# First norm of a two-layer decoder behind x's load alone; last norm done token tile by token tile

## The chip, the cores and the metric

The kernel runs on one core of one Trainium2 chip. The metric is device time in microseconds (us). Beside it stands one profiled execution, whose span runs from its first instruction to its last, and whose own device time is given with it. Engines: PE is TensorE, PEld its weight loads, DVE is VectorE, ACT is ScalarE, POOL is GpSimd, SP is SyncE, which issues nearly all DMAs (SPq).

## The reference, cut to what matters

256 tokens of 1024 features, two layers, float32. What is computed, with the long bodies left out:

```python
def rms_norm(x, g):
    y = x * rsqrt(mean(x * x, axis=-1) + 1e-6)
    return y * g

for i in range(2):
    h = rms_norm(x, attn_norm[i])
    x = x + mixing_layer(h, ...)        # one input projection, dilated + sparse attention, output projection
    h = rms_norm(x, ffn_norm[i])
    x = x + hierarchical_moe(h, ...)    # router, 2 of 16 experts per token
    gate = sigmoid(rms_norm(x, ple_norm[i]) @ w_ple_gate[i])
    x = x + gate * (p[i] @ w_ple_proj[i])
return rms_norm(x, final_norm)
```

The change touches the very first `rms_norm`, the last one, and the clearing of buffers around the first norm of each layer.

## The kernel before, in words

The 256 tokens lie as two token tiles of 128 partitions: `x[:, t, :]` with t = 0, 1. Each engine has its own program, written out by hand; they meet in semaphores, which count up through both layers (`cum(l, name, n)` is the n-th count within layer l).

**Loads.** SP issues, in this order, x (`x_in_sem`), a table of constants `tab` (`table_sem`: identity for transposes, the exponent -0.5 for the norm, attention costs), `small` (`small_sem`: norm gains, biases, small weights of one layer), then six 2 MB weight pieces into a ring of six slots, with a table of cost parts after the first piece (lines 1341 to 1347). The first piece, `P_KCV`, is what the first projection matmuls need. All later pieces wait until PE has used up the piece before them in their slot.

**A norm at a layer's start** (`norm(0)`, lines 804 to 808 on ACT, 977 to 985 on DVE). ACT squares and sums token tile 1 (line 806, with a second short instruction that reads the accumulator), DVE does tile 0 (line 979). DVE scales both sums to mean squares (line 983), POOL raises them to the power -0.5 (line 949, `inverse_rms`), then DVE scales tile 0 (line 985) and ACT tile 1 (line 808) into `xn`. PE transposes 16 blocks of 128x128 (`turn`, line 429), ACT and DVE bring them out of PSUM times the norm's gain, which lies in `small` (`evac_turned`, lines 814 and 992), and PE starts the projection (`features`, line 445; `tokens`, line 452).

**Order around it before the change.** In layer 0 ACT and DVE wait for x and then for `small` ahead of `norm(0)`, and PE waits for `small` ahead of `turn`. ACT's first function comes after that wait, and its table load with it. POOL waits for `tab` before anything else, then clears `blk` (line 954), does the power, and clears the four halves of `kbz` and `kaz` (lines 962 and 964) beside DVE's and ACT's scaling. DVE clears three buffers at the start (lines 1382 to 1384).

**Experts.** In each layer 48 pieces of 2 MB of expert weights stream through the same ring.

**The end.** The last block of each layer makes four quarters of x in the order (t, half) = (0,0), (1,0), (0,1), (1,1): PE's gate matmuls, ACT's tanh (line 943), and two DVE instructions (lines 1332 and 1335). After the fourth quarter of layer 1 the final norm runs over both tiles: ACT squares tile 1 (line 1367), DVE tile 0 (line 1392), one rescaling (line 1396), one power on POOL (line 1376), two DVE instructions of 1024 columns that multiply by the inverse root and by the final gain `fgain` (line 1399), and two stores of 512 KB, each behind its tile (line 1353).

Of the kernel before, what the change touches and what calls it, by code (L numbers as in the profile page):

```python
# [10 lines left out]
ALU = mybir.AluOpType  # L11
# [3 lines left out]
P = 128  # L15
DEPTH, SEQ, D = 2, 256, 1024
TT = SEQ // P
# [139 lines left out]
def build_trunk(nc, x_in, small_in, parts_in, table_in, fgain_in, w_in, w_out, w_ck1, w_cv1,  # L157
                w_eg, w_eu, w_ed, w_pg, w_pp, out):
    ctx = ExitStack()
    with ctx:  # L160
# [123 lines left out]
        def sem(name):  # L284
# [16 lines left out]
            ple_q ple_z ple_th ple_x padded""".split()  # L301
# [4 lines left out]
        def cum(l, name, n):  # L306

            return PER_LAYER[name] * l + n
# [107 lines left out]
        def pe_layer(pe, l):  # L416
# [20 lines left out]

            pe.wait_ge(small_sem, 16 * l + 16)
            turn(0, xn)
# [355 lines left out]
        def act_layer(act, l):  # L795
# [6 lines left out]
            act.wait_ge(small_sem, 16 * l + 16)  # L802
# [14 lines left out]
            norm(0)  # L817
            evac_turned(0, 0)
# [127 lines left out]
        def pool_layer(pool, l):  # L946
            def inverse_rms(n):
                pool.wait_ge(s["ms_ready"], cum(l, "ms_ready", n + 1))
                nc.gpsimd.tensor_tensor(rstd[:], sq[:], tab[:, C_POW:C_POW + TT], ALU.pow
                                        ).then_inc(s["rstd_ready"], 1)  # L950

            if l:
                pool.wait_ge(s["ple_x"], cum(l - 1, "ple_x", 4))
            nc.gpsimd.memset(blk[:], 0.0).then_inc(s["blk_zero"], 1)
            pool.wait_ge(s["blk_zero"], cum(l, "blk_zero", 1))
            inverse_rms(0)
            pool.wait_ge(s["rstd_ready"], cum(l, "rstd_ready", 1))
            for q in range(2):
                lo = HD - q * HD
                if q:  # L960
                    pool.wait_ge(s["zeroed"], cum(l, "zeroed", 2))
                nc.gpsimd.memset(kbz[lo:lo + HD, :, :, q, :], 0.0).then_inc(s["zeroed"], 1)
                pool.wait_ge(s["zeroed"], cum(l, "zeroed", 2 * q + 1))
                nc.gpsimd.memset(kaz[lo:lo + HD, :, q, :], 0.0).then_inc(s["zeroed"], 1)

            pool.wait_ge(s["wo_out"], cum(l, "wo_out", 1))
            nc.gpsimd.memset(y[:, 0:512], 0.0).then_inc(s["y_act"], 1)
            nc.gpsimd.memset(y[:, 512:1024], 0.0).then_inc(s["y_dve"], 1)
            nc.gpsimd.memset(pickT[:], 0.0).then_inc(s["pickT_ready"], 1)
            inverse_rms(1)  # L970
            inverse_rms(2)


        def dve_layer(dve, l, c):
# [20 lines left out]
            if l:  # L995
                dve.wait_ge(s["ple_x"], cum(l - 1, "ple_x", 4))
            else:
                dve.wait_ge(x_in_sem, 16)
            dve.wait_ge(small_sem, 16 * l + 16)
            norm(0)  # L1000
# [97 lines left out]

            cost_c = tab[:, C_CC:C_CC + TT * HB * NC].rearrange("p (n c) -> p n c", c=NC)
# [228 lines left out]
            for n in range(4):  # L1328
# [7 lines left out]
                                       op1=ALU.add).then_inc(s["ple_x"], 1)  # L1336

        with nc.Block() as block:
            @block.sync
            def _(sp):  # L1340
# [10 lines left out]
                for t in range(TT):  # L1351
                    sp.wait_ge(s["xn_dve"], cum(DEPTH, "xn_dve", t + 1))
                    sp.dma_start(o[:, t, :], xn[:, t, :]).then_inc(out_sem, 16)
                sp.wait_ge(out_sem, 16 * TT)
# [7 lines left out]
            @block.scalar  # L1362
            def _(act):
                for l in range(DEPTH):
                    act_layer(act, l)
                act.wait_ge(s["ple_x"], cum(DEPTH, "ple_x", 0))
                nc.scalar.activation(xn[:, 1, :], x[:, 1, :], ACT.Square, accum_out=sq[:, 1:2]
                                     ).then_inc(s["sq_act"], 1)

            @block.gpsimd  # L1370
            def _(pool):
                pool.wait_ge(table_sem, 16)
                for l in range(DEPTH):
                    pool_layer(pool, l)
                pool.wait_ge(s["ms_ready"], cum(DEPTH, "ms_ready", 1))
                nc.gpsimd.tensor_tensor(rstd[:], sq[:], tab[:, C_POW:C_POW + TT], ALU.pow
                                        ).then_inc(s["rstd_ready"], 1)

            @block.vector
            def _(dve):  # L1380
# [3 lines left out]
                V.memset(kcbd[:], 0.0).then_inc(s["padded"], 1)  # L1384
                dve.wait_ge(s["padded"], 3)
                dve.wait_ge(table_sem, 16)
                c = Chain(dve, s["chain_dve"])
                for l in range(DEPTH):
                    dve_layer(dve, l, c)
                dve.wait_ge(fgain_sem, 16)  # L1390
                dve.wait_ge(s["ple_x"], cum(DEPTH, "ple_x", 0))
                c.add(V.tensor_tensor_reduce(xn[:, 0, :], x[:, 0, :], x[:, 0, :], 1.0, 0.0, ALU.mult, ALU.add,
                                             sq[:, 0:1]))
                c.wait()
                dve.wait_ge(s["sq_act"], cum(DEPTH, "sq_act", 1))
                V.tensor_scalar(sq[:], sq[:], 1.0 / D, EPS, ALU.mult, ALU.add).then_inc(s["ms_ready"], 1)
                dve.wait_ge(s["rstd_ready"], cum(DEPTH, "rstd_ready", 1))
                for t in range(TT):
                    V.scalar_tensor_tensor(out=xn[:, t, :], in0=x[:, t, :], scalar=rstd[:, t:t + 1], in1=fgain,
                                           op0=ALU.mult, op1=ALU.mult).then_inc(s["xn_dve"], 1)  # L1400
# [58 lines left out]
```

## Time and profile before

| what | value |
|---|---|
| device time, median of 3 runs | 931.54 us (931.52 to 932.62) |
| device time of the profiled execution | 933.56 us |
| its span, first to last instruction | 931.8 us |
| PE busy | 868.2 us, 93% of the span |
| DVE busy | 282.5 us, 30% |
| ACT busy | 145.1 us, 16% |
| POOL busy | 17.9 us, 2% |
| share of PE in the chain that ended last | 85% |
| DMA rate while expert weights stream | about 428 GB/s |

The page cuts the span into 40 slices of 23.3 us. PE's digits and the bytes moved are:

```
PE   3999999789999999999979999996999999999895
PEclk9999999979999999999989999997999999999998
DMA  9785206419999999996124922172699999999301
```

Each digit is a share in tenths (9 is 90% or more). PE is full nearly everywhere; the first slice has a 3 and the last a 5. The clock row is the share of full speed that was granted to TensorE (1.00 is 2.4 GHz, 0.50 is 1.2 GHz).

### The profile page before, as it was taken

What the parts mean: (1) busy time and instruction counts of PE and PEld (TensorE: products, weight loads), DVE (VectorE), ACT (ScalarE), POOL (GpSimd) and SP (SyncE); (2) the same over time, 40 slices, a digit from 0 to 9 for tenths busy, and PEclk for the clock granted to TensorE, in tenths of its full rate; (3) what the DMA queues carried; (4) which work ended last, traced back from release to release, by engine and by line L of the source; (5) the groups of instructions that cost most, each with busy time, mean ns of one, the idle gap of its engine ahead of it and who ended that gap; (6) DMA issues with size and microseconds to landing.
All of it is one profiled execution on the core that took longest, in us unless ns stands there. A gap on an engine that the chain in (4) does not pass through costs nothing.

```text
span 931.8 us, 10893 instructions
## 1 busy us (share of the span) xinstructions
PE 868.2 (93%) x4192; PEld 479.4 (51%) x4192; DVE 282.5 (30%) x860; ACT 145.1 (16%) x395; POOL 17.9 (2%) x27
## 2 busy tenths in 40 slices
PE   3999999789999999999979999996999999999895
PEld 3887574354444344434468856644443444434342
DVE  2311482233222233222130118605212332222322
ACT  2020381100000000001111007601000000000011
POOL 2000000000000000000020000000000000000000
PEclk9999999979999999999989999997999999999998
DMA  9785206419999999996124922172699999999301
GB/s 379 314 318 219 95 1 239 168 58 392 430 428 429 428 429 428 429 426 267 74 91 181 358 94 91 30 287 90 263 392 423 434 428 428 429 428 428 155 1 45
DMA packets 18882, 256.87 MB, mean 276 GB/s; under 512 B 2080, under 2 KB 2080, under 8 KB 3232
## 3 DMA queue, kind: packets, MB, share of 16 engines
q1 hardware_dynamic: 17984, 245.93, 63.8%
q10 hardware_dynamic: 864, 10.49, 2.8%
q8 instruction: 22, 0.36, 0.2%
q14 instruction: 12, 0.10, 0.0%
HBM read 255.36 MB, written 1.05 MB: 275 GB/s over the span
## 4 chain that ended last, share of the span: by engine, by line
PE 85%; DVE 5%; issue 5%; DMA 3%; ACT 2%; POOL 0%; SPq 0%; DVEq 0%; POOLq 0%; ACTq 0%
PE ps L690 23%; PE ps L452 14%; PE ps L445 12%; PE ps L723 11%; PE ps L653 7%; PE ps L663 6%; DMA ring<-w_expert_up_dram 2%; PE ps L554 2%; PE ps L563 1%; PE ps L553 1%; PE ps L761 1%; PE ps L588 1%; PE ps L429 1%; PE ps L486 1%; ACT hT L814 1%
## 5 line engine op out<-in xcount | busy, mean ns | idle before, releaser
L690 PE MATMUL ps<-ring,work 128*64 128x512 f32 x960 | 209.3, 592 | 2.8 <-DVE work L1237 2.1
L452 PE MATMUL ps<-ring,hT 128*128 128x512 f32 (+2 forms) x448 | 155.1, 505 | 1.4 <-ACT hT L875 1.4
L690 PEld LDWEIGHTS ps<-ring,work 128*64 128x64 f32 x960 | 71.6, 137 | 136.8 <-issue 136.8
L452 PEld LDWEIGHTS ps<-ring,hT 128*128 128x128 f32 x448 | 76.4, 190 | 76.9 <-issue 74.6
L445 PE MATMUL ps<-hT,ring 128*128 128x256 f32 x512 | 113.7, 384 | 2.0 <-ACT hT L814 2.0
L723 PE MATMUL ps<-ring,work 128*64 128x512 f32 x512 | 113.4, 595 | 0.0
L445 PEld LDWEIGHTS ps<-hT,ring 128*128 128x128 f32 x512 | 98.1, 193 | 17.0 <-ACT hT L814 2.8
L723 PEld LDWEIGHTS ps<-ring,work 128*64 128x64 f32 x512 | 35.4, 137 | 66.7 <-issue 66.7
L653 PEld LDWEIGHTS ps<-work,xn 128*128 128x128 f32 x512 | 63.3, 205 | 12.1 <-issue 11.4
L663 PE MATMUL ps<-work 128*128 128x512 f32 x144 | 65.7, 596 | 3.4 <-DVE work L1284 2.0
L653 PE MATMUL ps<-work,xn 128*128 128x128 f32 x512 | 66.3, 291 | 0.6 <-DVE work L1221 0.6
L1247 DVE TENSOR_TENSOR x<-x,ps 128x512 f32<-128x512 f32 x72 | 49.5, 687 | 24.0 <-PE ps L663 24.0
L864 ACT ACTIVATE work<-work 128x128 f32<-128x128 f32 x96 | 42.5, 446 | 23.5 <-DVE work L1076 23.5
L1284 DVE COPY work<-ps 128x512 f32<-128x512 f32 x16 | 11.1, 693 | 105.4 <-PE ps L723 105.4
L663 PEld LDWEIGHTS ps<-work 128*128 128x128 f32 x144 | 25.7, 189 | 32.2 <-issue 30.4
L1279 DVE TENSOR_TENSOR work<-work,ps 128x512 f32<-128x512 f32 x16 | 11.0, 690 | 91.1 <-PE ps L690 91.1
L1275 DVE SCALAR_TENSOR_TENSOR work<-work,ps 128x512 f32<-128x512 f32 x16 | 11.0, 690 | 89.9 <-ACT work L909 89.9
L429 PE MATMUL ps<-tab,xn 128*128 128x128 f32 x64 | 12.7, 380 | 27.2 <-DVE xn L985 27.2
L911 ACT ACTIVATE work<-ps 128x512 f32<-128x512 f32 x16 | 9.6, 598 | 166.2 <-PE ps L671 166.2
L1237 DVE TENSOR_TENSOR work<-ps,small 128x512 f32<-128x512 f32 x32 | 22.2, 693 | 38.3 <-PE ps L653 38.3
L1090 DVE TENSOR_SCALAR work<-work 128x128 f32<-128x128 f32 x96 | 30.2, 357 | 1.7
L554 PE MATMUL ps<-work 128*128 128x256 f32 x96 | 28.7, 380 | 0.0
(166 smaller groups left out, 564.2 us busy)
## 6 DMA issues: line engine op xcount, KB each, us to landing
ring<-w_expert_up_dram SPq DMA_DIRECT2D x32, 2048.0 KB, 16.1
ring<-w_expert_down_dram SPq DMA_DIRECT2D x32, 2048.0 KB, 12.0
ring<-w_expert_gate_dram SPq DMA_DIRECT2D x28, 2048.0 KB, 13.6
ring<-w_in_dram SPq DMA_DIRECT2D x10, 2048.0 KB, 9.7
ring<-w_out_dram SPq DMA_DIRECT2D x4, 2048.0 KB, 8.8
work<-w_expert_gate_dram ACTq DMA_DIRECT2D x4, 2048.0 KB, 9.7
ring<-w_ple_gate_dram SPq DMA_DIRECT2D x4, 2048.0 KB, 15.3
ring<-w_cmp_k_dram SPq DMA_DIRECT2D x2, 2048.0 KB, 14.8
```

Of the source, the lines that this page charges most:

```text
L429: m = nc.tensor.transpose(ps[:, k // 2, at:at + P], src[:, t, k * P:(k + 1) * P], ident)
L445: m = mm(ps[:, bank, c:c + SEQ], w[:, k, col:col + P], hT[:, k, :], start=(k == 0), stop=(k == KT - 1))
L452: m = mm(ps[:, bank, c:c + n], hT[:, k, t * P:(t + 1) * P], w[:, k, col:col + n], start=(k == 0), stop=(k == KT - 1))
L554: mm(ps[:, b, P:3 * P], q[:, P:SEQ], k[:, :], start=True, stop=True).then_inc(s["score"], 1)
L653: m = mm(ps[:, 2 + k // 4, (k % 4) * P:(k % 4 + 1) * P], xn[:, t, k * P:(k + 1) * P], pick[:, t, :], start=(t == 0), stop=(t == 1))
L663: mm(ps[:, SCATTER_BANKS[n], :], pickT[:, t, :], y[:, half * 512:(half + 1) * 512], start=True, stop=True).then_inc(s["scattered"], 1)
L690: m = mm(ps[a * CAP:(a + 1) * CAP, b, :], xg[:, k, a * CAP:(a + 1) * CAP], w2[a][:, k, :], start=(k == 0), stop=(k == KT - 1))
L723: m = mm(ps[a * CAP:(a + 1) * CAP, 5 + half, :], actT[:, f, a * CAP:(a + 1) * CAP], w2[a][:, f, half * 512:(half + 1) * 512], start=(f == ...
L864: A(pr[:, j % BUF_W, c:c + n], cost[:, j % BUF_S, c:c + n], ACT.Exp, scale=-1.0, bias=low[:, j, t:t + 1], accum_out=den[:, j, t:t + 1]).th ...
L1090: ins = V.tensor_scalar(pr[:, j % BUF_W, lo:lo + n], pr[:, j % BUF_W, lo:lo + n], wgt[:, j, t:t + 1], *two, *((ALU.mult,) if kind == "a" e ...
L1237: V.tensor_tensor(xg[:, b * 4:b * 4 + 4, :], ps[:, 2 + b, :].rearrange("p (k n) -> p k n", k=4), gain(1, b * 4, 4).unsqueeze(2).to_broadca ...
L1247: V.tensor_tensor(xs, xs, ps[:, (7, 2, 3, 4)[n], :], ALU.add).then_inc(s["added"], 1)
```

## The change

At the start of layer 0, ACT and DVE wait for x alone ahead of the norm; the wait for `small` stands behind it, and on PE behind the transposes. DVE and POOL no longer wait for `tab` first: DVE does so before it first uses the attention costs, POOL before its power. POOL clears `blk`, `kbz` and `kaz` of layer 0 before the power; in layer 1 the clears of `kbz` and `kaz` wait for DVE's scaled tile (`xn_dve`). The buffer `kcbd` is cleared by an ACT Square of zeros, which is ACT's first function and stands before its wait for x. At the end a new function, `last_norm`, is called behind each quarter of x: squares and sum of the quarter, product of the quarter with `fgain`; after a tile's second quarter its mean square, its power on POOL, and its scaling in place. Of tile 1 DVE scales the first 512 columns and ACT the others. There are three stores: tile 0 whole, and tile 1 in halves.

```diff
-            pe.wait_ge(small_sem, 16 * l + 16)
             turn(0, xn)
+            pe.wait_ge(small_sem, 16 * l + 16)
             turned_in(0)
...
                 act.wait_ge(x_in_sem, 16)
-            act.wait_ge(small_sem, 16 * l + 16)
...
             norm(0)
+            act.wait_ge(small_sem, 16 * l + 16)
             evac_turned(0, 0)
...
             if l:
                 pool.wait_ge(s["ple_x"], cum(l - 1, "ple_x", 4))
-            nc.gpsimd.memset(blk[:], 0.0).then_inc(s["blk_zero"], 1)
...
+                clear_blocks()
+                inverse_rms(0)
+                pool.wait_ge(s["rstd_ready"], cum(l, "rstd_ready", 1))
+                pool.wait_ge(s["xn_dve"], cum(l, "xn_dve", 1))
+                clear_keys()
+            else:
+                clear_blocks()
+                clear_keys()
+                pool.wait_ge(s["zeroed"], cum(l, "zeroed", 4))
+                pool.wait_ge(table_sem, 16)
+                inverse_rms(0)
...
+        def last_norm(dve, t, half):
+            V = nc.vector
+            at = slice(half * 512, (half + 1) * 512)
+            V.tensor_tensor_reduce(y[:, at], x[:, t, at], x[:, t, at], 1.0 / D, 0.0, ALU.mult, ALU.add,
+                                   fsq[:, half, t:t + 1]).then_inc(s["fin_half"], 1)
+            if half:
+                dve.wait_ge(s["fin_half"], 2 * half + t + 1)
+                V.tensor_scalar(fms[:, t:t + 1], fsq[:, 1, t:t + 1], fsq[:, 0, t:t + 1], EPS, ALU.add, ALU.add
+                                ).then_inc(s["fin_sum"], 1)
+            if t == 0 and half == 0:
+                dve.wait_ge(fgain_sem, 16)
+            V.tensor_tensor(xn[:, t, at], x[:, t, at], fgain[:, at], ALU.mult).then_inc(s["fin_x"], 1)
+            if half:
+                dve.wait_ge(s["fin_x"], 2 * half + t + 1)
+                dve.wait_ge(s["fin_rstd"], t + 1)
+                n = 512 if t == TT - 1 else D
+                V.tensor_scalar(xn[:, t, 0:n], xn[:, t, 0:n], frstd[:, t:t + 1], None, ALU.mult
+                                ).then_inc(s["fin_dve"], 1)
...
             else:
                 dve.wait_ge(x_in_sem, 16)
+            norm(0)
             dve.wait_ge(small_sem, 16 * l + 16)
-            norm(0)
...
+                if l == DEPTH - 1:
+                    dve.wait_ge(s["ple_x"], cum(l, "ple_x", n + 1))
+                    last_norm(dve, t, half)
...
+                sp.wait_ge(s["fin_dve"], 1)
+                sp.dma_start(o[:, 0, :], xn[:, 0, :]).then_inc(out_sem, 16)
+                sp.wait_ge(s["fin_dve"], 2)
+                sp.dma_start(o[:, 1, 0:512], xn[:, 1, 0:512]).then_inc(out_sem, 16)
+                sp.wait_ge(s["fin_act"], 1)
+                sp.dma_start(o[:, 1, 512:D], xn[:, 1, 512:D]).then_inc(out_sem, 16)
...
+                act.wait_ge(s["padded"], 2)
+                nc.scalar.activation(kcbd[:].rearrange("p g n -> p (g n)"), vbd[:, 0, 0:P], ACT.Square
+                                     ).then_inc(s["padded"], 1)
...
+                act.wait_ge(s["fin_x"], 4)
+                act.wait_ge(s["fin_rstd"], TT)
+                nc.scalar.activation(xn[:, 1, 512:D], xn[:, 1, 512:D], ACT.Copy, scale=frstd[:, 1:2]
+                                     ).then_inc(s["fin_act"], 1)
...
+                for t in range(TT):
+                    pool.wait_ge(s["fin_sum"], t + 1)
+                    nc.gpsimd.tensor_tensor(frstd[:, t:t + 1], fms[:, t:t + 1], tab[:, C_POW:C_POW + 1], ALU.pow
+                                            ).then_inc(s["fin_rstd"], 1)
...
-                V.memset(kcbd[:], 0.0).then_inc(s["padded"], 1)
-                dve.wait_ge(s["padded"], 3)
-                dve.wait_ge(table_sem, 16)
+                dve.wait_ge(s["padded"], 2)
```

## Rows read from the trace of the kernel before

**Rows 1.** Timeline, 0 to 32 us: start, length, engine, line, operation, count, [idle before].

```profile
0.75 0.44 SPq L1341 DMA_DIRECT2D x<-x_rows_dram  x1
...
2.21 0.61 SPq L336 DMA_DIRECT2D ring<-w_in_dram  x1
...
6.74 0.95 POOL L954 MEMSET work<- 128x1024 f32 x1 [6.29 <-DMA tab<-tables_dram]
8.13 1.28 ACT L806 ACT_TABLE_LOAD   x1 [8.13 <-DMA small<-small_dram]
8.23 1.23 DVE L979 CUSTOM_DVE_ANT_0 xn<-x 128x1024 f32<-128x1024 f32 x1 [6.14 <-DMA small<-small_dram]
...
10.99 0.69 POOL L949 TENSOR_TENSOR rstd<-sq,tab 128x2 f32<-128x2 f32 x1 [3.30 <-DVE sq L983]
...
11.72 1.52 DVE L985 TENSOR_SCALAR xn<-x,rstd 128x1024 f32<-128x1024 f32 x1 [0.88 <-POOL rstd L949]
...
13.39 3.65 PE L429 MATMUL ps<-tab,xn 128*128 128x128 f32 x16 [13.39 <-DVE xn L985]
...
18.05 12.43 PE L445 MATMUL ps<-hT,ring 128*128 128x256 f32 x48 [1.02 <-ACT hT L814]
```

**Rows 2.** DMA issues of x and first weight piece: queue, size, us from issue to landing.

```profile
x<-x_rows_dram SPq DMA_DIRECT2D x1, 1024.0 KB, 5.0
...
ring<-w_in_dram SPq DMA_DIRECT2D x1, 2048.0 KB, 10.8
```

**Rows 3.** Timeline, start of layer 1.

```profile
467.45 1.23 DVE L979 CUSTOM_DVE_ANT_0 xn<-x 128x1024 f32<-128x1024 f32 x1
467.48 0.95 POOL L954 MEMSET work<- 128x1024 f32 x1 [30.11 <-DVE x L1335]
...
469.76 1.52 DVE L985 TENSOR_SCALAR xn<-x,rstd 128x1024 f32<-128x1024 f32 x1 [0.87 <-POOL rstd L949]
...
471.43 3.65 PE L429 MATMUL ps<-tab,xn 128*128 128x128 f32 x16 [6.19 <-DVE xn L985]
...
476.10 10.60 PE L445 MATMUL ps<-hT,ring 128*128 128x256 f32 x48 [1.02 <-ACT hT L814]
```

**Rows 4.** Line 985 alone: its four executions, ns min/median/max, first and last start.

```profile
L985 DVE TENSOR_SCALAR xn<-x,rstd x4: 752/1136/1519, 11.7 to 633.8; 128x1024 f32<-128x1024 f32 x4
```

**Rows 5.** Timeline, second norm of layer 1: the same 16 transposes.

```profile
634.64 1.97 PE L429 MATMUL ps<-tab,xn 128*128 128x128 f32 x16 [3.82 <-DVE xn L985]
```

**Rows 6.** Timeline, 922 us to the end.

```profile
922.33 0.69 DVE L1332 SCALAR_TENSOR_TENSOR work<-work,ps 128x512 f32<-128x512 f32 x1 [5.45 <-ACT work L943]
923.06 0.69 DVE L1335 SCALAR_TENSOR_TENSOR x<-work,x 128x512 f32<-128x512 f32 x1
...
923.89 1.23 DVE L1392 CUSTOM_DVE_ANT_0 xn<-x 128x1024 f32<-128x1024 f32 x1
...
925.16 0.17 DVE L1396 TENSOR_SCALAR sq<-sq 128x2 f32<-128x2 f32 x1
...
926.13 2.48 DVE L1399 SCALAR_TENSOR_TENSOR xn<-x,rstd,ring 128x1024 f32<-128x1024 f32 x2 [0.80 <-POOL rstd L1376]
927.45 1.54 SPq L1353 DMA_DIRECT2D out_dram<-xn  x2
```

**Rows 7.** DMA issues of the last stretch: the two stores.

```profile
out_dram<-xn SPq DMA_DIRECT2D x2, 512.0 KB, 2.7
```

**Rows 8.** Costliest groups on the page: a 512-column ACT copy out of PSUM.

```profile
L911 ACT ACTIVATE work<-ps 128x512 f32<-128x512 f32 x16 | 9.6, 598 | 166.2 <-PE ps L671 166.2
```

**Rows 9.** Busy time by stretch, PE alone: us, busy (count), granted clock, DMA share, GB/s.

```profile
21.00:22.00 1.00, 1.00 (x4) 1.00 0.69 295
22.00:23.00 1.00, 1.00 (x7) 1.00 1.23 524
...
475.00:476.00 1.00, 0.08 (x1) 0.63 0.00 0
```

**Rows 10.** Waits of the SP queue: issuing line and releaser, us in total, times, longest.

```profile
SPq L387 <- PE ps L690: 206.4, 28, 29.4
```

More of the change, by code:

```diff
@@ L300, in build_trunk @@
             scattered added
-            ple_q ple_z ple_th ple_x padded""".split()
+            ple_q ple_z ple_th ple_x padded fin_half fin_sum fin_rstd fin_x fin_dve fin_act""".split()
         s = {n: sem("l_" + n) for n in names}
@@ L435, in turned_in @@
                 pe.wait_ge(s["hT_dve"], cum(l, "hT_dve", KT // 2 * (event + 1)))
+            turn(0, xn)
             pe.wait_ge(small_sem, 16 * l + 16)
-            turn(0, xn)
             turned_in(0)
@@ L950, in inverse_rms, with clear_blocks, clear_keys @@
                                         ).then_inc(s["rstd_ready"], 1)
+            def clear_blocks():
+                nc.gpsimd.memset(blk[:], 0.0).then_inc(s["blk_zero"], 1)
+                pool.wait_ge(s["blk_zero"], cum(l, "blk_zero", 1))
+            def clear_keys():
+                for q in range(2):
+                    lo = HD - q * HD
+                    if q:
+                        pool.wait_ge(s["zeroed"], cum(l, "zeroed", 2))
+                    nc.gpsimd.memset(kbz[lo:lo + HD, :, :, q, :], 0.0).then_inc(s["zeroed"], 1)
+                    pool.wait_ge(s["zeroed"], cum(l, "zeroed", 2 * q + 1))
+                    nc.gpsimd.memset(kaz[lo:lo + HD, :, q, :], 0.0).then_inc(s["zeroed"], 1)
             if l:
                 pool.wait_ge(s["ple_x"], cum(l - 1, "ple_x", 4))
-            nc.gpsimd.memset(blk[:], 0.0).then_inc(s["blk_zero"], 1)
[L955 to L964, printed above, removed]
+                clear_blocks()
[9 more added lines that the diff above has]
+                inverse_rms(0)
             pool.wait_ge(s["wo_out"], cum(l, "wo_out", 1))
@@ L971, in pool_layer @@
             inverse_rms(2)
+        fsq = work[:, pr_at:pr_at + 2 * TT].rearrange("p (h t) -> p h t", h=2)
+        fms = work[:, pr_at + 2 * TT:pr_at + 3 * TT]
+        frstd = work[:, pr_at + 3 * TT:pr_at + 4 * TT]
+        def last_norm(dve, t, half):
[16 more added lines that the diff above has]
+                                ).then_inc(s["fin_dve"], 1)
         def dve_layer(dve, l, c):
@@ L1097, in evac_out @@
                               ).then_inc(s["oT_dve"], 1)
+            dve.wait_ge(table_sem, 16)
             cost_c = tab[:, C_CC:C_CC + TT * HB * NC].rearrange("p (n c) -> p n c", c=NC)
@@ L1350, in _ @@
                 o = out.rearrange("(t p) d -> p t d", p=P)
[L1351 to L1354, printed above, removed]
+                sp.wait_ge(s["fin_dve"], 1)
[4 more added lines that the diff above has]
+                sp.dma_start(o[:, 1, 512:D], xn[:, 1, 512:D]).then_inc(out_sem, 16)
+                sp.wait_ge(out_sem, 16 * 3)
             @block.tensor
@@ L1363, in _ @@
             def _(act):
+                act.wait_ge(s["padded"], 2)
+                nc.scalar.activation(kcbd[:].rearrange("p g n -> p (g n)"), vbd[:, 0, 0:P], ACT.Square
+                                     ).then_inc(s["padded"], 1)
                 for l in range(DEPTH):
                     act_layer(act, l)
-                act.wait_ge(s["ple_x"], cum(DEPTH, "ple_x", 0))
-                nc.scalar.activation(xn[:, 1, :], x[:, 1, :], ACT.Square, accum_out=sq[:, 1:2]
-                                     ).then_inc(s["sq_act"], 1)
+                act.wait_ge(s["fin_x"], 4)
+                act.wait_ge(s["fin_rstd"], TT)
+                nc.scalar.activation(xn[:, 1, 512:D], xn[:, 1, 512:D], ACT.Copy, scale=frstd[:, 1:2]
+                                     ).then_inc(s["fin_act"], 1)
             @block.gpsimd
             def _(pool):
-                pool.wait_ge(table_sem, 16)
                 for l in range(DEPTH):
                     pool_layer(pool, l)
-                pool.wait_ge(s["ms_ready"], cum(DEPTH, "ms_ready", 1))
-                nc.gpsimd.tensor_tensor(rstd[:], sq[:], tab[:, C_POW:C_POW + TT], ALU.pow
-                                        ).then_inc(s["rstd_ready"], 1)
+                for t in range(TT):
+                    pool.wait_ge(s["fin_sum"], t + 1)
+                    nc.gpsimd.tensor_tensor(frstd[:, t:t + 1], fms[:, t:t + 1], tab[:, C_POW:C_POW + 1], ALU.pow
+                                            ).then_inc(s["fin_rstd"], 1)
             @block.vector
@@ L1389, in _ @@
                     dve_layer(dve, l, c)
[L1390 to L1400, printed above, removed]
 def kernel(x, p, attn_norm, w_in, w_out, w_cmp_k1, w_cmp_k2, w_cmp_v1, w_cmp_v2, cmp_pos,
```

## The prediction

> **What bounds the kernel now.** I began with the page's table of engines and its 40 slices: PE is busy 93% of the span, and only the first and the last slice are mostly empty of matmuls. So what the change does must show at the two ends, and at the start of layer 1, where PE also stands still. I then read the timeline of these three places, the landing times of the DMAs, the clock by stretches, and the waits of the SP queue.
>
> At the start PE does nothing until 13.39 us and then waits once more, until 18.05 [rows 1]. The norm in front of it begins at 8.23, when `small` has landed, though it needs only x; x was issued at 0.75 and landed 5.0 later, at 5.75 [rows 1, 2]. On ACT a table load of 1.28 us stands between the landing and the squares. DVE's sum starts at 8.23 and its scaling at 11.72, 3.49 later [rows 1]; in layer 1, with no table load, the same two are 2.31 apart (467.45 to 469.76) [rows 3]. The scaling itself takes 1.52 in both layers' first norms [rows 1, 3] and 0.75 where POOL clears nothing [rows 4], so POOL's clears cost it 0.77 there.
>
> At the end PE is done when the last quarter of x is made, 923.06 + 0.69 = 923.75. Then come in sequence a sum of 1.27, 0.97 for rescaling and power, two scalings of 1.24, and a second store issued at about 928.64 (two issues in the 1.54 from 927.45) [rows 6], which lands 2.7 later [rows 7], at 931.34, with 0.46 more to the end of the span.
>
> **The start.** I take 0.15 us from x's landing to DVE's first instruction (ACT and DVE started 0.10 apart on `small` [rows 1]): 5.90 instead of 8.23. Add 2.31 [rows 3]: the scaling starts at 8.21. It takes 0.75 [rows 4], as POOL's clears are then over: 8.96. PE followed the scaling's end by 0.15 in both layers [rows 1, 3]: the transposes start at 9.11 instead of 13.39. That is **4.28 us**: 2.33 from x, 1.18 from the table load, 0.77 from the clears.
>
> What lies under it:
> - ACT's table load and a small Square run behind DVE's two clears, from about 2 us, 1.28 and under 1: done by 4.3, 1.4 before x. Without that cover the load's 1.28 comes back.
> - POOL now has five clears in front of its power. Nothing shows its start without the wait for `tab`; I take about 0.9. Each is priced at the 0.95 of the `blk` clear [rows 3], 4.8 in all, end about 6; held back by DVE's clears, at most 1 more. The power is due about 7.4 (5.90 + 2.31 less its 0.69 and the hand-overs [rows 1]), and `tab` lands at 6.74 [rows 1]. Cost 0; each us beyond the 0.4 to 1.4 of slack would cost one.
> - The moved wait for `small` stands in front of the first copies out of PSUM on ACT and DVE and of the projection on PE. These come no sooner than 11.4, and `small` is there at about 8.1. Cost 0. No DMA is moved on SP.
> - The next thing late is the weights. The projection starts 4.66 behind the first transpose (18.05 - 13.39), so at 13.77; its piece lands at 2.21 + 10.8 = 13.01 [rows 1, 2]. Only 0.76 is left, which is enough. If it landed later than that, PE would wait for it.
>
> Behind that, everything is tied to PE: the expert loads on SP waited mainly for PE's slots (206.4 us in 28 waits for line 690 alone) [rows 10], so the streams start earlier by the same amount.
>
> **Layer 1.** The clears of the keys now start when the scaling is over, so it should take 0.75 as in rows 4: **0.77 us**. They end some 4 us later, beside the transposes, and their first reader comes after several projections; behind them POOL has nothing until the output projection. Cost 0.
>
> **The end.** Three of four quarters are normalised while PE works: DVE had 5.45 us idle before the last quarter [rows 6], and the most that is put there (sum, mean, product, power, scaling of 1024 columns) is about 0.7 + 0.2 + 0.7 + 0.75 + 0.75, some 3.3 with hand-overs. Cost 0, and tile 0's store leaves early. Beyond 5.45 the last quarter would be late.
>
> After 923.75: DVE's sum of 512 columns starts at 923.85. 512 columns less are worth 0.55 (1.24 against 0.69 [rows 6]), so the mean starts 1.27 - 0.55 = 0.72 later, at 924.57; the product runs from 924.76 to 925.45. If POOL's power runs beside it, the scaling can start 0.97 after the mean [rows 6], at 925.54. If DVE's product holds the power back, it starts at 925.5 and the scaling at 926.2. No row has a power beside a DVE product. Two rows stand near: DVE's scaling was held to twice its time beside POOL's clear [rows 1, 4], while the sum beside a clear took its usual 1.23, and the clear its 0.95 [rows 3]. The power reads buffers, as the held scaling does and a clear doesn't, so I take it as held; the ends are 0 and 0.7.
>
> The Trainium skill ("SBUF — State Buffer", Who interferes with whom) says that a DVE instruction with two inputs in SBUF contends with a GpSimd instruction that reads SBUF and not with one that only writes. The undisturbed sum beside the clear [rows 3] agrees with the second half. By this rule the sum is the one with the power held, 924.7; without it, 924.0.
>
> Held, DVE scales 512 columns in about 0.4 (half of 0.75), to 926.6, and ACT its half in 0.60 [rows 8], to 926.8. SP issues the first half at 926.7 and the second at 927.1 (0.35 for an issue). A store of 256 KB lands within 2.7 [rows 7] and at best within 2.1, if half the bytes save half of the 1.2 us that 512 KB take at the page's 428 GB/s; I take 2.4, giving 929.5 against 931.34: **1.84 us**, with ends at 1.5 and 2.9 (power free, 2.1).
>
> **TensorE's clock.** The change also moves when the clock rises. In layer 0 matmuls came at the lower rate until about 22 us (4 a us, then 7 [rows 9]; the column reads 1.00 in both), 8.7 after the first transpose; the first 48 took 12.43. In layer 1 the clock rose at 475.7 (0.63 over that us [rows 9]), 4.3 after the first transpose, and the 48 took 10.60 [rows 3]. So a layer's start is worth up to 1.83 either way, and transposes at full clock 3.65 - 1.97 = 1.68 more [rows 3, 5]. The same two stages may exchange their luck; I put this at zero, with ends of -1.83 in layer 0 and +1.83 in layer 1. The Trainium skill ("TensorE: Matmul & The Clock Gate", Part 4: PE-mode transpose) says that transposes don't bring the full clock. Rows 9 disagree: in layer 1 it rose behind transposes alone, ahead of the first projection at 476.10. By the rule, later starts would all be like layer 0's, 1.83 dearer in layer 1.
>
> **Sum.** 4.28 + 0.77 + 1.84 = 6.89. From the profiled execution's span, 931.8 becomes 924.9, and its own time 933.56 becomes 926.7. That execution is 2.02 above the median of 931.54, which may be the profiler or the clock; taken from the median: **924.7 us**.
>
> **The rivals.**
> - The power isn't held (0.17): 924.0. For it speaks the sum that ran undisturbed beside POOL.
> - The clock rises early in layer 0 (0.17): 924.7 - 1.83 = 922.9. For it: layer 0 was the unlucky one. Against: its pause of about 1 us between transposes and projection stays.
> - The clock rises late in layer 1 (0.13): 924.7 + 1.83 = 926.5. For it: its stretch of transposes starts at another moment.
> - The gains at both layers' starts are swallowed by expert streaming, as DMA runs at 428 GB/s throughout it (0.03): only the end remains, 931.54 - 1.84 = 929.7. Against it, rows 10: the stream begins when PE lets it.
> - Slower (0.03): the clock stays at the lower level through the first 48 projection matmuls of both layers, because PE's early transposes are now followed by a pause for weights. At half rate 48 take about twice layer 1's 10.60, 21.2: 8.8 more in layer 0 and 10.6 in layer 1, so 924.7 + 19.4 = 944.1. It decides from 6.89 / (1 - 1/2), about 14 us of further low clock. Against it: the clock rose within 8.7 us of the first transposes both times.
> - The change doesn't do what it says where POOL's clears overrun (five at 1.5, as the held scaling, end at 8.4): then 1 us of the start is lost, 925.7; this is in the range, inside the forecast's chance.
>
> **How the numbers follow.** The forecast has 0.47. A measurement of this kernel can tell about 0.2%, 1.9 us, from no change. Faster by more than that are the forecast and the first three rivals, 0.94; the swallowed gain lies at the border, 0.03 for no change; slower 0.03. The range: downwards the early clock, with part of the free power, 921.8; upwards the late clock and a store at its slow end, 927.0.
>
> **What would show it.** In the changed profile: DVE's first sum at 5.9, its scaling at 8.2 and 0.75 long in both layers; transposes at 9.1; the projection at 13.8 with the weights landed before it; the power of tile 1 behind DVE's product, not beside it; the last store issued about 3.3 us after the last quarter instead of 4.9. The prediction is wrong if PE's first projection waits for a DMA, if POOL's clears run beyond 7.4, or if the clock's low stretches grow by more than 4 us.

## The result and the profile after

The changed kernel took 927.81 us (median of 6 runs, 925.40 to 929.92). The kernel before took 933.95, the median of its three runs shown ahead of the prediction (931.52 to 932.62) and three more (935.28 to 936.52). The ratio is 0.9936, 95% interval 0.991 to 0.9961. The forecast ratio was 924.7/931.54 = 0.9927, which lies inside that interval; the forecast time and its upper end, 927.0, do not hold the measured one. Over all runs of this study the kernel before has a mean of 933.97 (70 runs, 930.36 to 937.33), the changed one 928.49 (21 runs, 925.40 to 930.35): 5.5 us less, give or take 0.7, where 6.9 were forecast.

The profiled execution of the changed kernel has a span of 928.1 against 931.8, only 3.7 less. Its timeline at the start (start, length, engine, line, operation, count, [idle before and what ended it]), to be laid beside [rows 1]:

```profile
0.74 0.95 POOL L954 MEMSET work<- 128x1024 f32 x1 [0.29 <-POOLq L1487]
...
0.75 1.28 ACT L1409 ACT_TABLE_LOAD   x1 [0.75 <-PEq L1487]
...
4.76 0.94 POOL L964 MEMSET work<- 64x1024 f32 x1
...
5.91 1.22 DVE L1016 CUSTOM_DVE_ANT_0 xn<-x 128x1024 f32<-128x1024 f32 x1 [3.96 <-DMA x<-x_rows_dram]
...
7.52 0.70 POOL L950 TENSOR_TENSOR rstd<-sq,tab 128x2 f32<-128x2 f32 x1 [1.82 <-DVE sq L1020]
...
8.26 0.75 DVE L1022 TENSOR_SCALAR xn<-x,rstd 128x1024 f32<-128x1024 f32 x1 [0.92 <-POOL rstd L950]
...
9.16 3.65 PE L429 MATMUL ps<-tab,xn 128*128 128x128 f32 x16 [9.16 <-DVE xn L1022]
...
14.02 12.53 PE L445 MATMUL ps<-hT,ring 128*128 128x256 f32 x48 [1.22 <-DVE hT L1029]
```

Every instruction of the norm stands where it was forecast: the sum at 5.91, the scaling at 8.26 and 0.75 long, the transposes at 9.16, 4.23 earlier. POOL's five clears end at 5.70, well ahead of the power. The table load runs at 0.75. The projection starts 4.03 earlier, not 4.23: its pause behind the transposes has grown from 1.02 to 1.22.

The same timeline at the start of layer 1, beside [rows 3]:

```profile
466.10 0.75 DVE L1022 TENSOR_SCALAR xn<-x,rstd 128x1024 f32<-128x1024 f32 x1 [0.87 <-POOL rstd L950]
...
466.90 3.68 PE L429 MATMUL ps<-tab,xn 128*128 128x128 f32 x16 [5.33 <-DVE xn L1022]
...
471.75 12.36 PE L445 MATMUL ps<-hT,ring 128*128 128x256 f32 x48 [1.17 <-DVE hT L1029]
```

The scaling is 0.75 here too, and PE is idle 5.33 before the transposes instead of 6.19. But the 48 projection matmuls take 12.36 where they took 10.60: here the clock came back later. Busy time by stretch, PE alone (us, busy and count, granted clock, DMA share, GB/s), shows it, beside the last of [rows 9]:

```profile
475.00:476.00 1.00, 1.00 (x6) 0.84 0.00 0
...
634.00:635.00 1.00, 1.00 (x7) 0.50 0.90 385
```

In layer 1 the clock rises during 475 to 476, when the projection has run for over 3 us; and at 634, in the transposes of layer 1's second norm, it is at 1.2 GHz, where the kernel before had 2.4 [rows 5]. These two places cost this execution 1.8 and 1.2 us.

The end, beside [rows 6, 7]; the last two rows are DMA issues (size, us from issue to landing):

```profile
921.72 0.69 DVE L1373 SCALAR_TENSOR_TENSOR x<-work,x 128x512 f32<-128x512 f32 x1
922.45 0.69 DVE L995 CUSTOM_DVE_ANT_0 work<-x 128x512 f32<-128x512 f32 x1
...
923.18 0.21 DVE L999 TENSOR_SCALAR work<-work 128x1 f32<-128x1 f32 x1
923.31 0.68 DVE L1003 TENSOR_TENSOR xn<-x,ring 128x512 f32<-128x512 f32 x1
923.48 0.93 POOL L1424 TENSOR_TENSOR work<-work,tab 128x1 f32<-128x1 f32 x1 [5.94 <-DVE work L999]
924.50 0.72 ACT L1415 ACTIVATE xn<-xn,work 128x512 f32<-128x512 f32 x1 [3.53 <-POOL work L1424]
924.51 0.49 DVE L1008 TENSOR_SCALAR xn<-xn,work 128x512 f32<-128x512 f32 x1 [0.52 <-POOL work L1424]
...
925.41 0.43 SPq L1397 DMA_DIRECT2D out_dram<-xn  x1
```

```profile
out_dram<-xn SPq DMA_DIRECT2D x1, 256.0 KB, 2.1
out_dram<-xn SPq DMA_DIRECT2D x1, 256.0 KB, 2.3
```

From the end of the last quarter (922.41) to the end of the span it is now 5.69 us, where it was 931.8 - 923.75 = 8.05: 2.36 less. The power, of one column now, takes 0.93 beside DVE's product, against 0.69 for two columns with nothing on DVE beside it [rows 1]. It runs beside the product and ends 0.42 behind it.

### The profile page after: what moved, and what is told of

Same layout as the page of the kernel before. It is cut to its first block, busy times and chain, and to the rows that moved or that the text cites. A ratio compares the mean times of both kernels' runs of the same rounds, so it can differ in the third digit from the quotient of the medians.

```text
span 928.1 us, 10910 instructions
## 1 busy us (share of the span) xinstructions
PE 871.9 (94%) x4192; PEld 482.5 (52%) x4192; DVE 283.5 (31%) x870; ACT 145.2 (16%) x395; POOL 18.2 (2%) x28
## 4 chain that ended last, share of the span: by engine, by line
PE 86%; DMA 5%; DVE 5%; issue 2%; ACT 1%; POOL 0%; POOLq 0%; SPq 0%; DVEq 0%; ACTq 0%
PE ps L690 22%; PE ps L452 16%; PE ps L445 12%; PE ps L723 11%; PE ps L653 6%; PE ps L663 6%; DMA ring<-w_expert_up_dram 5%; PE ps L554 2%; PE ps L761 2%; PE ps L563 1%; PE ps L553 1%; PE ps L588 1%; PE ps L429 1%; PE ps L486 1%; DVE work L1113 1%
```

## Cutting the traces at PE's landmarks

To see where the rest of the gain went, I cut each trace at the first matmul of each stage (first transposes, projection, end of its first 48, second norm, router, first expert pair, last block) and added the stretches in three groups. "Steps" are the start up to the first transposes, both attention stages, the last blocks, the idle stretch in front of layer 1, and all from the last gate matmuls to the end. "Clock" are the stretches in which the granted clock is low for part of the time: transposes and first 48 matmuls of each layer, second norms, routers with the first gather. "Streams" are the two expert stages. All in us, worked out from the starts in PE's timeline; the last column is the span.

| trace | steps | clock | streams | span |
|---|---|---|---|---|
| before | 398.63 | 69.01 | 464.16 | 931.8 |
| look_b1 (before again) | 398.69 | 72.22 | 464.19 | 935.1 |
| look_b2 (before again) | 398.67 | 69.47 | 464.66 | 932.8 |
| after | 391.40 | 72.65 | 464.05 | 928.1 |
| r_after (after again) | 391.30 | 72.61 | 464.39 | 928.3 |
| r_after2 (after again) | 391.41 | 69.62 | 464.47 | 925.5 |
| look_a1 (after again) | 391.52 | 69.51 | 464.17 | 925.2 |
| look_a2 (after again) | 391.28 | 72.62 | 463.60 | 927.5 |

The steps agree within 0.25 us among traces of one kernel and differ by 7.3 between the kernels: 4.3 at the start, 0.9 in front of layer 1 and 2.3 at the end, less 0.1 in each attention stage (148.1 us before, 148.2 after), whose cause is open. The streams have the same mean (464.3 and 464.1). The clock column moves by 3 us from execution to execution of the same kernel; its means are 70.2 before and 71.4 after, of which 0.4 is the longer pause in two layers. The other 0.8 can't be told from nothing, with three and five traces.

## The experiments

**The changed kernel again, four times, and the kernel before again, twice.** No edit.

> The changed kernel once more, unchanged. Its first profiled execution lost 3.1 us of the gain in two stretches: the first 48 projection matmuls of layer 1 took 12.36 us instead of 10.59, and the transposes of layer 1's second norm ran at 1.2 GHz (the end of that stage moved from 2.5 us ahead to 1.1 us ahead). Theory A (the clock's phase differs from execution to execution, and nothing in the program took the 3.1 us): in this new trace the engines' steps at both ends have the same lengths (first DVE sum at 5.9, transposes at 9.1 to 9.2, span end 5.7 after the last quarter), but the low-clock stretches at the four places (two layer starts, two second norms) fall otherwise, and the span differs from 928.1 by up to 3 us with it. Rival B (the change itself makes layer 1 start at a low clock, always): again 12.3 to 12.5 for the 48 matmuls of layer 1 and again about 928.

> The kernel before, unchanged, for another trace. Cut at PE's landmarks, two traces of the changed kernel agree within 0.3 us in every stretch except those in which the clock is low for part of the time (first 48 projection matmuls of a layer 10.4 to 12.4, second norm 3.3 to 4.6, router and gather 11.5 to 15.6) and the expert streams (231.2 to 233.0). Theory A (luck of the clock): this trace of the kernel before has 12.3 or 10.4 in either layer, and layer 1 not always at 10.4. Rival B (the kernel before always has 10.4 in layer 1, and the changed one always 12.3): 10.4 in layer 1 again.

> The changed kernel, unchanged, for another trace. Theory A: layer 1's 48 matmuls take 10.4 to 12.4, not the same as in its two traces so far. Rival B: 12.2 to 12.4 again.

> The kernel before once more; as for the first such look. With four or five traces of either kind, the sum of the stretches that hang on the clock (two layer starts, two sets of 48, two second norms, two routers) should have about the same mean in both kernels by theory A, and be 2 us or more larger in the changed kernel by rival B.

> The changed kernel once more, for a fourth trace; theory A: other values in layer 1 than 12.2 to 12.4 in at least one of the two looks; rival B: the same again.

> The changed kernel, unchanged, as the reference of this job: by its 15 runs so far 928.6 on the mean, against 934.0 for the kernel before (42 runs).

r_after took 929.43 (7 runs, 927.81 to 930.35; ratio 0.9947, 0.9929 to 0.9966) and r_after2 928.53 (6 runs; 0.9949, 0.9932 to 0.9966). The four single executions took 936.93 and 934.58 (look_b1 and look_b2, the kernel before), 927.01 and 929.29 (look_a1 and look_a2, the changed one). r_after's trace alone spoke for rival B: 12.44 and 12.40 for the 48 matmuls. The later traces speak against it. The first 48 projection matmuls of both layers, timeline of the kernel before again (look_b1):

```profile
18.15 12.90 PE L445 MATMUL ps<-hT,ring 128*128 128x256 f32 x48 [1.02 <-ACT hT L814]
...
477.88 10.60 PE L445 MATMUL ps<-hT,ring 128*128 128x256 f32 x48 [1.02 <-ACT hT L814]
```

the kernel before once more (look_b2):

```profile
18.09 10.60 PE L445 MATMUL ps<-hT,ring 128*128 128x256 f32 x48 [1.01 <-ACT hT L814]
...
474.54 12.47 PE L445 MATMUL ps<-hT,ring 128*128 128x256 f32 x48 [1.02 <-ACT hT L814]
```

and the changed kernel (look_a1):

```profile
14.07 10.60 PE L445 MATMUL ps<-hT,ring 128*128 128x256 f32 x48 [1.55 <-DVE hT L1029]
...
470.19 10.60 PE L445 MATMUL ps<-hT,ring 128*128 128x256 f32 x48 [1.17 <-DVE hT L1029]
```

Either kernel can have either length in either layer, with the same instructions in the same order. look_a2 was long in both layers again; r_after2 was short in both, and so were start_only and late_product (below), which differ from the changed kernel only at the end. Of the seven traces with this start three were long in layer 1, of the three of the kernel before one. So the traces do not show that the mean differs: the changed kernel's clock column is 1.2 larger, where rival B gave 2 or more.

The timed runs leave 1.4 us: the steps' 7.3, less 0.4 for the pause, are 6.9, and 5.5 were measured. As steps and streams stay level, what remains is the clock; that is by exclusion and not shown. The mean granted clock is 0.977 in the timed runs of both kernels, but it can't decide: traces with 69.5 and with 72.6 in the clock column (look_a1, after) both have 0.977.

**The start alone.** The changed kernel with the last norm and the stores of the kernel before.

```diff
-                if l == DEPTH - 1:
-                    dve.wait_ge(s["ple_x"], cum(l, "ple_x", n + 1))
-                    last_norm(dve, t, half)
...
+                for t in range(TT):
+                    sp.wait_ge(s["xn_dve"], cum(DEPTH, "xn_dve", t + 1))
+                    sp.dma_start(o[:, t, :], xn[:, t, :]).then_inc(out_sem, 16)
```

> The changed kernel with the end of the kernel before (one norm over both tiles, two stores). Theory A: span end 8.05 us after the last quarter as before; 2.4 us slower than the changed kernel on the mean, with up to 3 us either way from the clock. Rival (the end hides nothing, as the stores set it): within 1 us of the changed kernel, and in the trace 6 us or less from the last quarter to the end.

931.20 (12 runs, 927.20 to 932.51; ratio 0.9968, 0.9955 to 0.9982), 1.8 slower in the median than r_after in the same job (1.3 on the mean), with spreads too wide to tell that from the 2.4 expected. In the trace the last quarter is done at 917.38 and the span ends at 925.4, 8.0 later, as in the kernel before: the end's share of the gain, 2.3 to 2.4, goes with the last norm and the stores, and the stores don't hide it.

**The clock held up.** Both kernels with matmuls that nobody reads in PE's idle stretches.

```diff
+                pe.wait_ge(s["padded"], 2)
+                zeros = vbd[:].rearrange("p g n -> p (g n)")
+                for _ in range(4):                       # 6 in the kernel before
+                    nc.tensor.matmul(ps[:, 7, :], zeros[:, 0:P], zeros, start=True, stop=True)
...
+            if l:
+                pe.wait_ge(s["ple_th"], cum(l - 1, "ple_th", 1))
+                fill(5, 0, tab)
             turn(0, xn)
...
+            fill(4, 0, tab)
             turn(1, xn)
...
             m.then_inc(s["routed"], 1)
+            fill(2, 7, tab)
```

> The kernel before, with matmuls that nobody reads put into PE's idle stretches (6 of zeros at the start, 5 ahead of layer 1's first transposes, 4 ahead of each second norm's, 2 in the router), so that the clock does not fall there. Theory A: the transposes of all four norms take about 2.0 us, the first 48 matmuls 10.4 to 10.6 in both layers, the gathers behind the routers 3.84; the kernel is 8 to 11 us faster than before, and its executions lie within about 1.5 us of each other. Rival C (the spread of the executions comes from the expert streams or from the chip, not from the clock): also faster, but spread over 4 us as the unpinned ones.

> The changed kernel with the same fillers (4 at the start, as it starts sooner). Theory A: faster than the kernel before with fillers by the full sum of what the trace shows at both ends: 4.2 (start) + 0.8 (layer 1's scaling) + 2.4 (end) = 7.4 us, between 6.6 and 8.2. Rival B (something besides the clock eats half): 3.5 to 4.5 us between the two pinned kernels.

pin_before: 929.10 (12 runs, 925.39 to 931.96), 4.7 faster than the kernel before instead of 8 to 11, and spread over 6.6 us; pin_after: 920.35 (5 runs, 919.57 to 921.40; ratio 0.9853, 0.9831 to 0.9875). The medians differ by 8.8, above the forecast of 6.6 to 8.2; the means, 928.6 and 920.5, by 8.1. The pair was not alike: the fillers of pin_before ended at about 9.6, the granted clock was 0.50 from 13.3 on, and its transposes took 3.50. What pin_after showed is the next limit. Its transposes ran at full clock, and the projection waited for its weights (the second line holds the first 24 of the 48 matmuls):

```profile
9.16 1.95 PE L433 MATMUL ps<-tab,xn 128*128 128x128 f32 x16 [0.80 <-DVE xn L1031]
13.15 7.11 PE L452 MATMUL ps<-hT,ring 128*128 128x256 f32 x24 [2.04 <-DMA ring<-w_in_dram]
```

Behind this wait the granted clock fell to 0.50 as well, and the 48 took 12.29.

**The same, better covered.** 9 matmuls at the start of the kernel before, and short ones behind each set of transposes and between the router's steps.

```diff
+            fill(2 if l else 4, 7, tab, 256)             # layer 0 of the kernel before: 2
             turned_in(0)
...
+            fill(1, 7, tab)
             turned_in(1)
...
             m.then_inc(s["counted"], 1)
+            fill(1, 7, tab, 256)
```

> The kernel before with more fillers: 9 of zeros at the start (they end shortly before the first transposes at 13.4), one behind each set of transposes, and shorter ones between the router's steps. In the first kernel of this kind the 6 at the start ended at 9.6, the clock fell at 13.4 and rose at 16.7, and its executions spread over 6.6 us (925.4 to 932.0). Theory A (all of that spread is the clock): transposes 1.95 us and 48 projection matmuls 10.6 in both layers, gathers 3.84, no low clock while PE works, executions within 2 us of each other, about 925. Rival C (the spread has another cause): spread over 4 us as before.

> The changed kernel with the same fillers (4 at the start). With transposes at full clock the first projection was ready before its weights and waited for their DMA until 13.15. Theory A: its start moves against the pinned kernel before by 16.3 - 13.15 = 3.2 us only (the weights take the place of the norm), layer 1 by 0.8, the end by 2.4, so 6.4 us faster than the kernel before with these fillers, between 5.6 and 7.2. Rival B (the change loses half of its gain somewhere besides the clock): 3 to 4.5.

pin2_before: 927.21 (5 runs, 925.77 to 927.65). pin2_after: 920.50 (4 runs, 919.23 to 922.62; ratio 0.9852, 0.983 to 0.9873). Their medians differ by 6.7 and their means by 6.1, where theory A gave 6.4 and rival B 3 to 4.5. The 48 matmuls, first of pin2_before, then of pin2_after:

```profile
16.67 10.60 PE L453 MATMUL ps<-hT,ring 128*128 128x256 f32 x48 [0.50 <-ACT hT L827]
```

```profile
13.10 10.60 PE L453 MATMUL ps<-hT,ring 128*128 128x256 f32 x48 [0.29 <-DMA ring<-w_in_dram]
```

With the clock the same in both, the projection moves by 3.57, as weights that land at 13.0 take the norm's place; with 0.84 in layer 1 and 2.30 at the end that is 6.71, less 0.1 in each attention stage. So with the clock held in both kernels no half of the gain is missing; nine runs do not settle the last us. The spread of pin2_before is 1.9 us, where pin_before's was 6.6; pin2_after's is 3.4.

Not all went as expected. Both kernels with these fillers lose about 4 us at the end of layer 0's experts (that stream takes 235.2 and 236.1, where it takes 231 to 233 in the eight traces above): PE stood 3.39 us there in pin2_before and 4.25 in pin2_after for nothing that the profile shows. Why is open. The two profiled executions differ by only 4.6 (spans of 925.4 and 920.8), as the changed one lost some 2 us more there and right behind it.

**The clears beside the scaling again**, on pin2_after:

```diff
...
+            clear_blocks()
+            if l == 0:
+                pool.wait_ge(table_sem, 16)
+            inverse_rms(0)
+            pool.wait_ge(s["rstd_ready"], cum(l, "rstd_ready", 1))
+            clear_keys()
```

> The changed kernel with the fillers, and POOL clears kbz and kaz beside the scaling again, in both layers. Theory: DVE's scaling takes 1.52 instead of 0.75 us in both layers' first norms; in layer 0 this costs 0 to 0.2, as the weights land at 13.0 anyway; in layer 1 it costs 0.77. In all 0.8 us slower than the changed kernel with the fillers. Rival (the clears beside the scaling cost both layers): 1.5.

922.31 (4 runs, 920.97 to 922.92), 1.8 over pin2_after, but the ranges overlap and the two profiled executions stand the other way round (919.2 and 920.8). The trace tells more: DVE's scaling takes 1.52 again in both layers; layer 1's is

```profile
464.47 1.52 DVE L1031 TENSOR_SCALAR xn<-x,rstd 128x1024 f32<-128x1024 f32 x1 [0.87 <-POOL rstd L963]
```

and the first matmul of the projection comes 0.11 later in layer 0 and the first transposes of layer 1 0.76 later relative to what is before them: 0.87 in all, near the theory's 0.8. The timing leaves it open.

**The table load behind x again**, on pin2_after: ACT's Square of zeros left out, `kcbd` cleared by DVE, and 5 matmuls at the start instead of 4.

```diff
-                act.wait_ge(s["padded"], 2)
-                nc.scalar.activation(kcbd[:].rearrange("p g n -> p (g n)"), vbd[:, 0, 0:P], ACT.Square
-                                     ).then_inc(s["padded"], 1)
...
+                V.memset(kcbd[:], 0.0).then_inc(s["padded"], 1)
```

> The changed kernel with the fillers (5 at the start), and the function table loaded behind x's landing again (kcbd cleared by DVE as before). Theory: the norm is 1.2 us later (transposes at 10.3 instead of 9.15), but the first projection, which waited for its weights until 13.15, is at about 13.3: 0.2 us slower than the changed kernel with the fillers. Rival (the weights do not bind): 1.2 us slower.

919.98 (4 runs), no slower than pin2_after, for another reason than either theory's. ACT's timeline:

```profile
0.74 1.28 ACT L818 ACT_TABLE_LOAD   x1 [0.74 <-PEq L1502]
5.67 1.06 ACT L818 ACTIVATE xn<-x 128x1024 f32<-128x1024 f32 x1 [3.64 <-DMA x<-x_rows_dram]
```

The load did not go back. In the kernel before, ACT's first function had two waits in front of it, and the load began at 8.13, released by `small` [rows 1]. With the wait for x alone in front, the load runs at 0.74 and only the function waits. So the 1.18 us came with the moved wait, and the Square of zeros brings nothing at the start.

**PE's pause behind the transposes.** On the changed kernel: two short matmuls in it (fill_gap), or the wait for `small` put between the token tiles' transposes (wait_mid); then the first edit on both kernels in one job (gap_before, gap_after).

```diff
+            for _ in range(2):
+                mm(ps[:, 7, 0:256], tab[:, 0:P], tab[:, 0:256], start=True, stop=True)
             turned_in(0)
```

> The changed kernel with two short matmuls (256 columns) that nobody reads in PE's pause between the first transposes and the first projection of each layer; no other filler. Theory D (PE's pause behind the transposes is what keeps the clock low there): the 48 projection matmuls take 10.4 to 10.6 in both layers, and the mean falls by 2 to 4 us against the changed kernel. Rival (chance of the execution, the pause has no part in it): 12.2 to 12.4 as often as before, mean within 0.7 us of the changed kernel.

> The changed kernel with PE's wait for small between the two token tiles' transposes instead of behind them. By both theories the stretch from the first transpose to the first projection goes back from 4.86 to 4.66 in both layers, 0.4 us in all. Theory E (the growth of the pause from 1.02 to 1.22 costs 1.4 us of clock on the mean): 1.5 to 2 us faster than the changed kernel. Rival (it doesn't): 0.2 to 0.6 faster, which these runs hardly tell from nothing.

> The kernel before with the two short matmuls that nobody reads in PE's pause behind the first transposes of each layer. Theory (the change is worth 7.3 us and the pause costs both kernels clock, the changed one more): mean about 932, 1 to 2.5 us faster than the kernel before, and 6.5 to 8 slower than gap_after. Rival (the missing part of the gain is lost elsewhere): 5 to 6 slower than gap_after.

> The changed kernel with the same two matmuls, as in fill_gap (924.8 on the mean of six). Theory: 924 to 925.5 again, 48 projection matmuls 10.4 to 10.6 in both layers.

fill_gap: 924.57 (6 runs, mean 924.8; ratio 0.9909, 0.9894 to 0.9925), against 928.53 of the changed kernel in that job (mean 928.3). gap_after: 924.44 (6 runs; 0.9908, 0.9879 to 0.9936). Both layers of gap_after ran their 48 at full clock:

```profile
13.73 10.60 PE L447 MATMUL ps<-hT,ring 128*128 128x256 f32 x48
```

```profile
468.63 10.60 PE L447 MATMUL ps<-hT,ring 128*128 128x256 f32 x48 [0.30 <-issue]
```

So in the changed kernel this pause does cost clock, 3.5 us on the mean (925.0 over the 12 runs of both against 928.5). wait_mid brought the stretch in front of the projection back to 4.66 and 4.70 from 4.86, as forecast, but its time, 928.20 (6 runs, 925.36 to 929.72), can't be told from the changed kernel's; theory E's 1.5 to 2 us do not show. And gap_before was a miss: 933.97 (12 runs, mean 934.1; ratio 1.000, 0.9984 to 1.0016), no faster than the kernel before. In its layer 1 the fillers ran at the low clock and pushed the projection back:

```profile
472.28 1.91 PE L441 MATMUL ps<-tab 128*128 128x256 f32 x4
473.99 10.89 PE L447 MATMUL ps<-hT,ring 128*128 128x256 f32 x48
```

With the pause filled the kernels differ by 8.8 on the mean in that job (934.1 and 925.3), more than the 7.3 of the steps. gap_before's one trace had its 48 short in both layers too, so it does not show why filling the pause serves the changed kernel and not the one before. That stays open. The pair speaks for the view that the changed kernel lost clock at this pause, without proving it.

**The product behind the power.**

```diff
+            if half:
+                dve.wait_ge(s["fin_rstd"], t + 1)
             V.tensor_tensor(xn[:, t, at], x[:, t, at], fgain[:, at], ALU.mult).then_inc(s["fin_x"], 1)
             if half:
                 dve.wait_ge(s["fin_x"], 2 * half + t + 1)
-                dve.wait_ge(s["fin_rstd"], t + 1)
```

> The changed kernel, but in the last norm the product with fgain of a tile's second quarter waits for POOL's power, so that no DVE instruction runs beside the power. In the changed kernel the power took 0.92 to 0.93 beside the product, and the end came 5.69 behind the last quarter. Theory (the product holds the power back): the power takes 0.69 as in the kernel before, and the end comes 0.3 to 0.5 later, since the product's 0.69 now stands behind it. Rival (a power of one column takes 0.92 in any case): 0.92 again, and the end 0.6 to 0.8 later.

```profile
917.63 0.55 POOL L1425 TENSOR_TENSOR work<-work,tab 128x1 f32<-128x1 f32 x1 [6.32 <-DVE work L999]
918.22 0.69 DVE L1005 TENSOR_TENSOR xn<-x,ring 128x512 f32<-128x512 f32 x1 [0.67 <-POOL work L1425]
```

Alone, the power of one column takes 0.55, not 0.93: the product beside it costs it 0.38. The end comes 0.34 later, so the order of the change is the better one. (One execution, 924.39, with the 48 matmuls short in both layers.)

## Why the prediction was wrong where it was, step by step

- **The start**, forecast 4.28: 4.23 in the profiled execution, 4.3 over the traces. x's landing, the norm's 2.31, the scaling's 0.75 and POOL's clears all held. The table load was counted right and explained wrongly: it needed no other function in front, as pin2_table shows.
- **The moved wait for `small`**, forecast 0: 0.2 in each layer on PE, the pause of 1.02 that became 1.22; wait_mid gives it back. Another 0.1 in each attention stage was in no term.
- **The weights as the next limit**: right. They landed before the projection at the low clock (14.02), and bound it at 13.1 once the transposes were at full clock.
- **Layer 1**, forecast 0.77: 0.86 in the stretch in front of its transposes.
- **The end**, forecast 1.84, with ends at 1.5 and 2.9: 2.36. The power was held, but by 0.38 and not by the 0.7 taken. It ran beside the product, where the prediction wanted it behind, and the last store was issued 3.0 behind the last quarter, not 3.3. The Trainium skill ("SBUF — State Buffer", Who interferes with whom) says that a DVE instruction with two SBUF inputs contends with a GpSimd instruction that reads SBUF; the trace agrees, 0.55 alone and 0.93 beside the product. Stores of 256 KB landed in 2.1 and 2.3.
- **Sum**, forecast 6.89: 7.3 in the steps of eight traces, less 0.4 for the pause, is 6.9. That it comes so near is in part luck: the end brought 0.5 more than its term, and the pause and the attention stages, which had none, cost 0.6.
- **The base**, "taken from the median": this is the step that failed, and the larger error, 2.4 us. The three runs of the kernel before had 931.54 in the middle, where 70 runs have a mean of 933.97 and lie between 930.4 and 937.3. Three runs do not fix such a level to 0.2%. With 933.97 as the base the sum gives 927.1, beside 927.81 and 928.5 measured; from the profiled execution's own time it gave 926.7. The range of 921.8 to 927.0 was built round the wrong level.
- **The clock**, "I put this at zero": the second step that missed, by 1.4 us on the mean (5.5 measured against 6.9). What took this 1.4 is not shown; the clock is what steps and streams leave over. In the profiled execution the clock took 3.0. The rival "late in layer 1" had the price, 1.83 against 1.77, and a chance of 0.13; three of the five traces of the changed kernel paid it in layer 1, but so did one of the three of the kernel before. Both errors point the same way.
- **The rivals**: the streams swallowed nothing (464.3 and 464.1), POOL's clears did not overrun, and nothing made it slower. Of the rival "slower" one part was seen, in pin_after alone: behind a wait of 2.04 for the weights the first 48 took 12.29. The Trainium skill ("TensorE: Matmul & The Clock Gate", Part 4: PE-mode transpose) says that transposes do not bring the full clock. look_b1's layer 1 disagrees again: the granted clock was 0.61 over 476 to 477, where its transposes ended, and 1.00 over 477 to 478, ahead of the first projection at 477.88. look_b2's layer 1, 12.47 for the 48, would fit the page.

## What to carry to other kernels

Take the level of the kernel before from as many runs as its spread asks for: here single executions lay between 930.4 and 937.3, the median of three lay 2.4 us below the mean of 70, and the change was worth 5.5. Take what the clock can do from several traces too: where PE idles at a stage's start, the same 48 matmuls came out 1.8 us apart in executions of one kernel. Read a gain in the stretches that do not hang on the clock (here 7.3, the same to 0.25 us in every trace), and try giving PE something to do in the pauses: two short matmuls took the changed kernel from 928.5 to 925.0, though they did nothing for the kernel before, and fillers in all idle stretches took it to 920.5. Look at what waits in front of ACT's first function: with two waits its table load began at 8.13, with one at 0.74.

## What the runs showed of the hardware that was not expected

- The same 48 matmuls took 10.60 or 12.4 to 12.9 us in executions of the same kernel on the same order of instructions.
- POOL's power of one column took 0.55 alone and 0.92 to 0.93 beside a DVE product of 512 columns.
- With fillers at the start, PE then stood idle for 3.80 us in pin_before: the granted clock was 0.98 over that stretch and 0.50 right behind it, and the 16 transposes took 3.50. In pin2_before, where PE stood idle for 1.41, they took 1.94.
- ACT's table load took 1.28 us; with two waits in front of the first function it began at 8.13, when `small` had landed, with one wait at 0.74.
